# The last addition of the mixed branches on VectorE, and the sums of six tiles on GpSimd behind each out projection

## The edit

First, VectorE adds branch 2 to the mixed pair itself, right behind its gating product; GpSimd keeps the addition of branch 1 and then only the low parts. Second, in norm 0 and in the norms with odd numbers GpSimd keeps a running total of the squares in `root` and of x in `pair_sum`: two additions of one tile each for pairs 1 and 2. TensorE multiplies these totals once, behind the last piece, so three constant products per total are left in place of five. ScalarE's squares wait for GpSimd and no longer for TensorE; the square of the mean, which is written to `root`, also waits for the product that reads it.

```diff
+        def added_up(s):
+            return s == 0 or s % 2 == 1
...
 # TensorE, class Norm
-                    s, first = self.s, k == 0
+                    s, first = self.s, k == 0 or added_up(self.s)
...
-                    add_means(self.squares, rope_tmp[k % 2][:, 0, :], first, False)
+                    add_means(self.squares, root if added_up(s) else rope_tmp[k % 2][:, 0, :], first, False)
...
                 def before(self, k):
-                    if k >= self.lag:
+                    if k >= self.lag and not added_up(self.s):
...
-                    for k in range(KT // 2 - self.lag, KT // 2 - 1):
+                    for k in range(KT // 2 - 2 if added_up(s) else KT // 2 - self.lag, KT // 2 - 1):
                         self.pair(k)
...
 # ScalarE
                     if k >= 2:
-                        act.wait_ge(*at("pe_sums", s, "square", k - 2))
+                        act.wait_ge(*at("pool_pair" if added_up(s) else "pe_sums", s, "square", k - 2))
...
                         act.wait_ge(*at("pe_sums", s, "mean", "all"))
+                        act.wait_ge(*at("pe_sums", s, "square", 2))
...
-                        act.wait_ge(*at("pool_step", "mix", l, c, 2))
+                        act.wait_ge(*at("dve_step", "mixed", l, c))
...
 # VectorE, mix(n, c)
+                    if n == 2:
+                        after(("dve_mixed", l, c, 2), ("pool_step", "mix", l, c))
+                        dve.e.tensor_tensor(pair(t1, c), pair(t1, c), flat(g), ALU.add)
...
 # GpSimd
+                def add_pair(self, k, total, first, second, what):
+                    s = self.s
+                    if k and added_up(s):
+                        after(("pool_pair", s, what, k - 1))
+                        pool.e.tensor_tensor(total, total, first, ALU.add)
+                        after(("pool_step", s, what, k))
+                        pool.e.tensor_tensor(total, total, second, ALU.add)
+                    else:
+                        pool.e.tensor_tensor(total, first, second, ALU.add)
...
                 for c in range(4):
-                    mix(1, c)
-                for c in range(4):
-                    mix(2, c)
-                    if c:
-                        rests(c - 1)
-                rests(3)
+                    after(("dve_mixed", l, c, 1))
+                    pool.e.tensor_tensor(pair(t1, c), pair(t1, c), flat(Mix.gate(1, c)), ALU.add)
+                for t in range(KT):
+                    rest_of_tile(h[:, t, 1, :], t1[:, t, :], h[:, t, 0, :], "mixed", l, t)
```

More of the change, by code:

```diff
@@ L538, in pair @@
                     pe.wait_ge(*at("pool_pair", s, "square", k))
-                    add_means(self.squares, rope_tmp[k % 2][:, 0, :], first, False).then_inc(*up("pe_sums", s, "square", k))
+                    add_means(self.squares, root if added_up(s) else rope_tmp[k % 2][:, 0, :], first, False).then_inc(*up("pe_sums", s, "square", k))
                 def before(self, k):
-                    if k >= self.lag:
+                    if k >= self.lag and not added_up(self.s):
                         self.pair(k - self.lag)
@@ L1153, in tensor_program @@
             begin = Norm(0, proj, 1)
-            for k in range(KT // 2):
-                begin.before(k)
             begin.end()
@@ L1229, in end @@
                     exp_set()
-                    act.wait_ge(*at("pe_sums", s, "square", 1))
+                    act.wait_ge(*at("pool_pair" if added_up(s) else "pe_sums", s, "square", 1))
                     for t in (KT - 2, KT - 1):
@@ L1484, in gates_out @@
                         n0, c0_ = divmod(4 * n + c - 5, 4)
-                        act.wait_ge(*(at("pool_step", "mix", l, c0_, n0) if n0 else at("dve_mixed", l, c0_, n0)))
+                        act.wait_ge(*(at("pool_step", "mix", l, c0_) if n0 else at("dve_mixed", l, c0_, n0)))
                     for j in range(2):
@@ L2163, in mix @@
                     dve.e.tensor_tensor(flat(g) if n else pair(t1, c), flat(g), bank_of[("piece", "br", l, c, n)], ALU.mult).then_inc(*up("dve_mixed", l, c, n))
+                    if n == 2:
+                        after(("dve_mixed", l, c, 2), ("pool_step", "mix", l, c))
+                        dve.e.tensor_tensor(pair(t1, c), pair(t1, c), flat(g), ALU.add).then_inc(*up("dve_step", "mixed", l, c))
                 attend(("fox", l), 8, look, settle, lambda i: i % 2 + 1, q.pt,
@@ L2494, in __init__ @@
                     self.s, self.layer = s, s > PLAIN
+                def add_pair(self, k, total, first, second, what):
+                    s = self.s
+                    if k and added_up(s):
+                        after(("pool_pair", s, what, k - 1))
+                        pool.e.tensor_tensor(total, total, first, ALU.add).then_inc(*up("pool_step", s, what, k))
+                        after(("pool_step", s, what, k))
+                        pool.e.tensor_tensor(total, total, second, ALU.add).then_inc(*up("pool_pair", s, what, k))
+                    else:
+                        pool.e.tensor_tensor(total, first, second, ALU.add).then_inc(*up("pool_pair", s, what, k))
                 def run(self):
@@ L2499, in run @@
                         if self.layer:
-                            if k:
+                            if k and not added_up(s):
                                 after(("pe_sums", s, "mean", k - 1))
                             after(("dve_x", s, 2 * k + 1))
-                            pool.e.tensor_tensor(pair_sum, x[:, 2 * k, :], x[:, 2 * k + 1, :], ALU.add).then_inc(*up("pool_pair", s, "sum", k))
+                            self.add_pair(k, pair_sum, x[:, 2 * k, :], x[:, 2 * k + 1, :], "sum")
                         r = rope_tmp[k % 2]
                         after(("act_square", s, "pair", k))
-                        pool.e.tensor_tensor(r[:, 0, :], r[:, 0, :], r[:, 1, :], ALU.add).then_inc(*up("pool_pair", s, "square", k))
+                        self.add_pair(k, root if added_up(s) else r[:, 0, :], r[:, 0, :], r[:, 1, :], "square")
                     if s < N_NORMS - 1:
@@ L2527, in hybrid @@
                 book.close("pool", ("mixer", l))
[L2529 to L2537, removed]
-                for c in range(4):
-                    mix(1, c)
-                for c in range(4):
-                    mix(2, c)
-                    if c:
-                        rests(c - 1)
-                rests(3)
+                for c in range(4):
+                    after(("dve_mixed", l, c, 1))
+                    pool.e.tensor_tensor(pair(t1, c), pair(t1, c), flat(Mix.gate(1, c)), ALU.add).then_inc(*up("pool_step", "mix", l, c))
+                for t in range(KT):
+                    rest_of_tile(h[:, t, 1, :], t1[:, t, :], h[:, t, 0, :], "mixed", l, t)
                 Norm(1 + 2 * l).run()
```

## The program it belongs to

```
# first block, each layer: br0, br1, br2 are the products of the branches with w_br
mixed = sigmoid(g0) * br0 + sigmoid(g1) * br1 + sigmoid(g2) * br2
x = x + gate * (mixed @ w_o)
h = x * rsqrt(mean(x * x) + 1e-6) * gain + shift
# second block, each layer
x = layer_norm(ALPHA * x + (1 + gate) * (mixer_out @ w_out), g, b)
```

## Baseline

| | before |
|---|---|
| time, median of 3 (lowest, highest) | 2587.68 us (2585.83, 2588.8) |
| profiled execution, its own time | 2586.35 us |
| its span | 2584.6 us |
| mean granted TensorE clock | 0.963 |
| TensorE busy | 2387.6 us (92%) |
| VectorE busy | 1744.2 us (67%) |
| ScalarE busy | 1222.4 us (47%) |
| GpSimd busy | 383.5 us (15%) |
| TensorE's share of the chain that ended last | 83% |
| VectorE's, ScalarE's and GpSimd's share of it | 6%, 3%, 3% |

### One profiled run, no edit

One profiled execution on the slowest core, in us unless ns is written; L12 is line 12 of the kernel. 1 busy time (PEld: TensorE's weight loads), 2 busy tenths in 40 slices (PEclk: granted clock), 3 DMA queues, 4 the chain that ended last, 5 costly groups with the idle time before them and its releaser, 6 DMA issues.

```text
span 2584.6 us, 43745 instructions
## 1 busy us (share of the span) xinstructions
PE 2387.6 (92%) x18398; PEld 2273.1 (88%) x18398; DVE 1744.2 (67%) x2880; ACT 1222.4 (47%) x1916; POOL 383.5 (15%) x370
## 2 busy tenths in 40 slices
PE   2999979999999799997999899999998999997998
PEld 1998979999989799986999778999998999876997
DVE  4775868877758777765766677765787755564444
ACT  3454445555544454544544455444645434445443
POOL 1020140011201410100300203102002201103101
PEclk9999989999999899988999999999999999998999
DMA  7664757766648667752577413774732754322552
GB/s 283 220 225 151 278 196 261 275 247 216 213 158 284 222 246 291 259 197 106 216 274 288 152 66 142 277 283 180 276 116 99 289 200 163 115 82 78 200 180 82
DMA packets 74110, 522.32 MB, mean 202 GB/s; under 512 B 8214, under 2 KB 8250, under 8 KB 12730
## 3 DMA queue, kind: packets, MB, share of 16 engines
q1 hardware_dynamic: 73914, 519.53, 55.6%
HBM read 518.45 MB, written 1.05 MB: 201 GB/s over the span
## 4 chain that ended last, share of the span: by engine, by line
PE 83%; DVE 6%; ACT 3%; POOL 3%; DMA 2%; issue 2%; SPq 0%; POOLq 0%; DVEq 0%; ACTq 0%
PE banks_b L455 16%; PE banks_b L456 16%; PE banks_b L457 16%; PE banks_a L601 5%; PE banks_a L599 5%; PE banks_a L600 5%; PE banks_b L490 2%; PE banks_b L491 2%; PE banks_b L492 2%; PE banks_b L473 2%; PE banks_b L474 2%; PE banks_b L479 1%; DVE w L1738 1%; DMA raw<-in_w_mg 1%; DMA raw<-in_w_ada 1%
## 5 line engine op out<-in xcount | busy, mean ns | idle before, releaser
L1738 DVE TENSOR_TENSOR w<-raw,w 128x1024 fp32r<-128x1024 f32 (+1 forms) x716 | 840.8, 1215 | 409.4 <-ACT w L1184 408.8
L455 PE MATMUL banks_b<-h,w 128*128 128x256 f32 x3208 | 926.2, 289 | 28.9 <-POOL h L2485 16.5
L456 PE MATMUL banks_b<-h,w 128*128 128x256 f32 x3208 | 915.5, 285 | 0.0
L457 PE MATMUL banks_b<-h,w 128*128 128x256 f32 x3208 | 915.2, 285 | 0.0
L1184 ACT ACTIVATE w<-raw 128x1024 fp32r<-128x1024 f32 (+1 forms) x716 | 693.4, 1018 | 337.5 <-PE banks_a L601 104.9
L455 PEld LDWEIGHTS banks_b<-h,w 128*128 128x128 f32 x3208 | 623.7, 194 | 36.1 <-issue 22.6
L456 PEld LDWEIGHTS banks_b<-h,w 128*128 128x128 f32 x3208 | 624.0, 195 | 3.0 <-issue 2.9
L457 PEld LDWEIGHTS banks_b<-h,w 128*128 128x128 f32 x3208 | 623.7, 194 | 0.0
L1755 DVE CUSTOM_DVE_ANT_0 raw<-raw,c_rows 128x1024 f32<-128x1024 f32 x288 | 382.1, 1363 | 34.4 <-DMA raw<-in_w_ada 19.4
L599 PE MATMUL banks_a<-y,w 128*128 128x256 f32 x1056 | 299.8, 284 | 0.0
L601 PE MATMUL banks_a<-y,w 128*128 128x256 f32 x1056 | 298.8, 283 | 0.0
(11 more groups left out here) (358 smaller groups left out, 3397.8 us busy)
## 6 DMA issues: line engine op xcount, KB each, us to landing
raw<-in_ada_w SPq DMA_DIRECT2D x96, 1024.0 KB, 5.0
raw<-in_ffn_in SPq DMA_DIRECT2D x88, 1024.0 KB, 4.9
raw<-in_w_ada SPq DMA_DIRECT2D x48, 1024.0 KB, 4.9
raw<-in_w_up SPq DMA_DIRECT2D x44, 1024.0 KB, 4.9
raw<-in_ffn_out SPq DMA_DIRECT2D x44, 1024.0 KB, 4.9
raw<-in_w_in SPq DMA_DIRECT2D x40, 1024.0 KB, 4.9
raw<-in_w_mg SPq DMA_DIRECT2D x24, 1024.0 KB, 5.1
raw<-in_w_down SPq DMA_DIRECT2D x22, 1024.0 KB, 4.9
```

What stands on the lines that cost most here:

```text
L455: pe.e.matmul(out, w[:, k, 0, c], act[:, k0 + k, 0, :], start=(k == 0), stop=False)
L456: pe.e.matmul(out, w[:, k, 0, c], act[:, k0 + k, 1, :], start=False, stop=False)
L457: m = pe.e.matmul(out, w[:, k, 1, c], act[:, k0 + k, 0, :], start=False, stop=(k == kts - 1))
L1738: dve.e.tensor_tensor(lo, raw, hi.bitcast(F32), ALU.subtract).then_inc(*up("dve_w_lo", t, z))
```

## On the chip

Run time stayed within half a per cent, down by 0.42%.

| | after |
|---|---|
| time, median of 6 (lowest, highest) | 2577.07 us (2574.07, 2579.32) |
| ratio to the kernel before, 95% interval | 0.9958 (0.9947 to 0.9968) |
| profiled execution, its own time; span | 2577.77 us; 2576.0 us |
| mean granted TensorE clock | 0.964 |
| TensorE, VectorE, ScalarE, GpSimd busy | 2381.5, 1749.4, 1221.6, 395.1 us |

The kernel before took 2588.05 us beside it (median of 6). So the change saves 11.0 us. GpSimd's share of the chain fell from 3% to 1%, VectorE's rose from 6% to 9%: work of VectorE is now where waits end.

The account below looks back on a forecast made before the run. TensorE was taken to carry 83% of the chain. Mixing 7.8 plus constant products 8.7 minus 2.5 for waits and slower VectorE gave 14 us, cut to 12 for later weight waits: from 2587.7 to 2576 us, range 2569 to 2584.

Parts of the forecast that it names:

- The mixing: End of the mixing, first block's two layers: VectorE adds for itself, TensorE resumes at 344.2, not 348.1; 3.9 us twice, 7.8 us.
- The constant products: Between pieces on TensorE's path: four layer norms lose 1.74 us each, norms 1 and 3 lose 0.87 us each; 8.7 us.
- if GpSimd keeps up: Condition on the 8.7 us: GpSimd's four additions per pair take 6.9 us against 6.6 us between groups of products.
- VectorE would be slowed a little: Layer norms: VectorE slowed a little, with TensorE waiting some 0.5 us in each norm; together 2.5 us taken off.
- Later waits for weights: After the gains: waits for weights take back some of the 14 us, so 12 us was forecast.
- The strongest way to a slower kernel: Longer GpSimd additions slow VectorE's weight splitting; six out projections cost 3 us each, mixing half won: about 2602 us; slower 0.03.
- The norm at the start of the program: Norm 0, before the layers: its changed sums were counted as nothing.

## Afterwards

### Why the prediction was right in its total and wrong in one of its terms

The measured 2577.07 us lie inside the range of 2569 to 2584 us and 1 us from the 2576 us forecast. The main cause of the outcome is the last addition of the mixed branches on VectorE: with it alone the kernel took 2580.41 against 2588.68 us, 8.3 us, where the full change saves 11.0 us (2577.07 against 2588.05 us). With the sums on GpSimd alone it took 2586.38 us, ratio 0.9994 (0.9984 to 1.0003). That the total came out so near is luck: a term that was 3.7 us too large met two that erred the other way.

- **The mixing, forecast to gain 3.9 us in each of the two layers of the first block, was right in mechanism and in size.** The argument was that GpSimd has fallen behind, adds a pair in 2.24 us, then makes four low parts in 5.73 us, and holds TensorE with them; VectorE would add in 0.67 us, and two low parts would be left. In the trace VectorE added in 0.69 us, the two low parts took 2.94 us, and TensorE went on at 343.46, where 344.2 was forecast. Counted from the start of the mixing, TensorE went on 4.3 and 3.8 us sooner in the two layers with the full change, and 4.0 us in both with only the addition moved. What lies between this and the gain of each layer, 5.2 and 3.2 us with the full change, is clock: in the first layer TensorE was back from half to full clock 3.4 us behind its restart and not 5.3 us, in the second 6.0 us and not 4.7 us.
- **The constant products were over-sized: forecast were 8.7 us saved on TensorE, less 2.5 us for waits and a slower VectorE, so 6.2 us; measured were 2.5 us.** The 1.74 us for each of the four layer norms behind an out projection do leave TensorE's path between the pieces. But the step "if GpSimd keeps up" looked at GpSimd alone. The last tiles of x come from VectorE, which first makes the low parts of the next weights (its splitting, two subtractions of 128x1024). That took 2.36 us in the kernel before and 3.44 us now, because GpSimd's new additions run beside it. So before the first of these norms TensorE waits 0.54 us for GpSimd and then 0.78 us for x. A layer norm keeps 0 to 0.4 us, save the last with 1.65 us, where VectorE has no products for the modulation columns to make and had 1.73 us of idle time to lose. The norms behind the two out projections of the first block kept 0.06 us each of the 0.87 us forecast. Two runs show it: with half of GpSimd's additions left out the splitting took 2.36 us again and the kernel 2572.49 us; with all of them, but the splitting behind the last additions to x, it took 2572.07 us. Both are some 5 us below the full change.
- **That VectorE would be slowed a little was a term, but in the wrong place.** It was counted as part of the 2.5 us, as a small cost anywhere; it sat directly ahead of the last tiles of x, which TensorE still needed. The row that showed the overlap, 1.72 us for a GpSimd addition beside VectorE, was read for GpSimd only. The Trainium skill, in "SBUF — State Buffer", section "SBUF: two separate sides", says that GpSimd and a VectorE operation with two SBUF inputs take a shared pair of ports as "an exclusive lock, not a bandwidth split". The trace agrees as far as it goes: a GpSimd addition of 0.74 us becomes 1.6 to 1.8 us beside VectorE's splitting, which reads two tiles of SBUF, and two splittings grow by 1.08 us in all.
- **Later waits for weights, forecast to take back 2 us, did not.** With only the addition moved, the kernel was 7.5 us ahead of the kernel before at the first out projection's norm of the second block, and 7.8 us at the end. So the total was met since errors cancelled: 3.7 us too much for the norms against 2 us of giving back that did not come and 0.6 us more from the mixing, which is clock in part.
- **The strongest way to a slower kernel, six out projections that cost 3 us each, did not come.** Its mechanism was there, slower splitting and late additions of GpSimd, but not its size: the additions came 0.54 us late for TensorE's product, x another 0.78 us, and the loss only used up the gain.
- **The norm at the start of the program, counted as nothing:** its last step came 0.22 us later than before with the full change and 0.75 us later with the old sums and only the addition moved, so no effect of the sums can be seen.

### What to carry to other kernels

When an engine in the middle of a chain is behind, find how much of its queue stands in front of the last piece of work, not how long its one operation takes: moving four additions off GpSimd removed one addition and two low parts from the path. Before work is moved from TensorE to GpSimd, look for who delivers the input behind it, and what VectorE runs beside it: here 1.74 us per layer norm were saved and most or all of it lost again in three of four, because VectorE's splitting slowed from 2.36 to 3.44 us ahead of the last tile. Work that fills buffers for later belongs behind the delivery that someone waits for; the order alone was worth some 5 us here. It brought nothing in the two norms of the first block, where too few products of TensorE cover the work that was put behind.

### What was not expected of the hardware

TensorE's clock fell to half in some executions at places where it stayed full in others, with the same instructions. In the attention of layer 1 the full change has such a stretch, 6.8 us long, and the kernel before has none. Windows of the kernel before, then of the kernel after, with the columns in the order TensorE, its weight loads, VectorE, ScalarE, GpSimd, then granted clock and DMA:

```profile
750.00:755.00 5.00, 5.00 (x40) 4.63 (x40) 3.85 (x9) 3.16 (x7) 0.00 (x0) 1.00 0.00 0
755.00:760.00 5.00, 3.85 (x30) 3.37 (x29) 2.79 (x6) 1.59 (x6) 0.72 (x1) 1.00 0.93 347
```

```profile
750.00:755.00 5.00, 4.97 (x40) 4.49 (x38) 3.27 (x7) 0.82 (x3) 0.58 (x1) 1.00 0.71 252
755.00:760.00 5.00, 3.54 (x8) 2.09 (x8) 0.61 (x3) 1.63 (x6) 0.14 (x1) 0.64 0.41 170
760.00:765.00 5.00, 5.00 (x30) 4.96 (x30) 2.08 (x5) 1.60 (x4) 0.00 (x0) 0.67 0.09 8
```

TensorE was busy for 4.97 of the 5 us before. The lead over the kernel before went from 4.6 us in the feed-forward part ahead of it to 0.8 us at the mixing behind, so 3.8 us were lost there. The kernel with only the addition on VectorE has none there, but one near 97 us, where the kernel before has none. Its windows:

```profile
95.00:100.00 5.00, 4.86 (x19) 4.13 (x20) 4.93 (x8) 4.28 (x8) 0.00 (x0) 0.66 0.74 311
...
755.00:760.00 5.00, 3.50 (x25) 2.69 (x24) 1.59 (x5) 2.32 (x8) 0.72 (x1) 1.00 0.93 375
```

The kernel that leaves half of GpSimd's additions out has both stretches. It falls to half clock near 759 us, in a window in which TensorE is busy for the same 3.50 of 5 us as in the last line above, where the clock stays full:

```profile
755.00:760.00 5.00, 3.50 (x22) 2.95 (x22) 1.44 (x5) 2.22 (x8) 0.73 (x1) 0.89 0.92 375
760.00:765.00 5.00, 5.00 (x17) 3.58 (x16) 0.79 (x4) 1.24 (x5) 0.00 (x0) 0.50 0.02 8
```

The six executions of the kernel after have spans from 2572.3 us at a mean clock of 0.967 to 2577.5 us at 0.964, and the profiled one, 2576.0 us, is the third longest. So single spans of one and the same kernel differ by up to 5.2 us here, and stages were compared one by one. The Trainium skill, in "TensorE: Matmul & The Clock Gate", section "Part 1: The HAM clock gate (the "warmup" mystery)", says of the gate that "activity releases the throttle". The trace agrees with it behind the mixing, where the clock rises 3.4 to 6.0 us after TensorE has gone on; for the stretch near 757 us the busy share just ahead (4.97 of 5 us) does not tell why it came. That stays open.

What the clock adds to the gain of the mixing differs in the same way. TensorE went on 4.3 and 3.8 us sooner in the two layers of the full change's trace, and the layers gained 5.2 and 3.2 us; with only the addition moved it was 4.0 and 4.0 us, and the layers gained 3.8 and 3.7 us. Why the clock rises sooner behind one restart than behind the other stays open.
